# Leaving out TensorE's filler products at the stage boundaries of a two-block network kernel

### Which function is being tuned?

```python
# first block, layer 0 and layer 1
h = gdn_mixer(x, ...)                     # gated delta rule, 8 heads, chunks of 64
x = layer_norm(ALPHA * x + h, ...)
x = layer_norm(ALPHA * x + swiglu(x, w1, w3, w2), ...)
h = s5_mixer(x, ...)                      # complex state space model, 64 groups, then a GLU
x = layer_norm(ALPHA * x + h, ...)
x = layer_norm(ALPHA * x + moe_swiglu(x, ...), ...)          # 8 experts, top 2
# second block
z = rmsnorm(x, g_mix) @ w_in              # short convolution and spatial gating
x = x + concatenate([y_conv, y_sgu]) @ w_out
x = x + hierarchical_moe(rmsnorm(x, g_ffn), ...)             # 4 groups of 8 experts
gate = sigmoid(rmsnorm(x, g_ple) @ w_ple_gate)
x = x + gate * (p @ w_ple_proj)
return rmsnorm(x, g_final)
```

### What does the change do?

All 16 calls of `awake` are left out, with the function: 149 products in all. No other instruction, wait or order of work is touched.

```diff
-        def awake(n, b):
-
-            for _ in range(n):
-                mm(bank[b][:, 0:P], ident, ident)
...
-            awake(4, 5)
             turned_out(0)
-            awake(6, 5)
             projected(0, 0)
             turned_out(1)
...
             projected_split(1, 1, range(2, 4))
-            awake(16, 4)
@@ s5_tensor @@
-                if z == DC - 2:
-                    awake(6, 0)
                 pe.wait_ge(sem("s5_post"), z + 1)
...
             read_out(DC - 2)
-            awake(3, 0)
             glu_rows(0, 0)
             read_out(DC - 1)
...
             logits(1, 1)
-            awake(6, 4)
@@ moe1_tensor @@
-            awake(29, 4)
             pe.wait_ge(dved, M1_DVE[-1, "s3"])
...
-            awake(4, 4)
             for m in range(len(MEMBERS)):
@@ moe2_tensor @@
-                if g == 0:
-                    awake(6, 0)
                 if even:
                     pe.wait_ge(actd, M2_ACT[g - 1, "xh3"])
...
                     pack(g)
-                awake(4, 3)
                 turn(LAST_PACK)
@@ sums_tensor @@
                 ins.then_inc(sem("turned"), 1)
-            awake(17, 0)
@@ the stream of TensorE @@
                 router_sums_tensor(pe)
-                awake(16, 4)
                 turn_half(pe, 1, xres, 0)
-                awake(6, 4)
                 turn_half(pe, 1, xres, 1)
...
                 overflow_tensor(pe, 0)
-                awake(14, 0)
                 turn_half(pe, 4, xres, 0)
-                awake(6, 0)
                 turn_half(pe, 4, xres, 1)
                 pe.wait_ge(sem("xT_ready"), 4 * (TSTAGE[4] + 1) - 2)
-                awake(6, 0)
                 pe.wait_ge(sem("x_rounded"), 4)
```

### What does the profiler show before the change?

The page is one execution under the profiler, slowest core; times in us unless marked ns, Lnnn a source line. Parts: engine busy times, 40 slices in busy tenths (PEclk is TensorE's granted clock), DMA queues, the critical chain, the costliest instruction groups (busy, mean ns, idle before and its releaser), DMA issues.

```text
span 1506.3 us, 24252 instructions
## 1 busy us (share of the span) xinstructions
PE 1427.9 (95%) x10268; PEld 1006.3 (67%) x10268; DVE 843.3 (56%) x1348; ACT 565.4 (38%) x826; POOL 36.5 (2%) x34
## 2 busy tenths in 40 slices
PE   6999999999999989999899988999999999999896
PEld 6988879999988878874588437984443443443435
DVE  5777696899979679940688108772212112121127
ACT  5674246464543447730576003432111110110114
POOL 0000100000030000000000001000000000000001
PEclk9999999999999999999999999999999999999999
DMA  9441035454431239999999994599999999999991
GB/s 349 169 168 59 2 112 213 173 222 170 179 144 59 84 136 419 406 365 415 415 420 375 419 421 163 208 425 375 428 426 429 426 426 427 426 427 427 424 399 44
DMA packets 48354, 443.45 MB, mean 294 GB/s; under 512 B 6768, under 2 KB 7280, under 8 KB 17008
## 3 DMA queue, kind: packets, MB, share of 16 engines
q1 hardware_dynamic: 47088, 438.36, 71.6%
q10 hardware_dynamic: 1152, 3.46, 0.6%
HBM read 440.75 MB, written 1.05 MB: 293 GB/s over the span
## 4 chain that ended last, share of the span: by engine, by line
PE 76%; DVE 11%; DMA 8%; ACT 3%; issue 2%; PEldq 0%; ACTq 0%; PEld 0%; SPq 0%; DVEq 0%
PE psum L239 74%; DMA sb_spare<-moe_up 3%; DMA sb_work<-moe_up 3%; DVE sb_ring_r L1278 2%; DMA sb_work<-moe_last 1%; DMA sb_ring<-moe_last 1%; DVE sb_work L3038 1%; PE psum L2823 1%; PE psum L2228 0%; DVE sb_work L1372 0%; DVE sb_ring_r L522 0%; DVE sb_ring_r L2150 0%; DVE sb_work L1370 0%; DVE sb_work L1371 0%; DMA sb_xT<-x_cols 0%
## 5 line engine op out<-in xcount | busy, mean ns | idle before, releaser
L239 PE MATMUL psum<-sb_work 128*64 128x512 f32 (+13 forms) x3548 | 323.1, 342 | 21.0 <-DVE sb_work L3038 7.8
L239 PEld LDWEIGHTS psum<-sb_work 128*64 128x64 f32 (+5 forms) x3548 | 160.9, 142 | 158.0 <-issue 137.4
L239 PE MATMUL psum<-sb_ring,sb_work 128*64 128x512 f32 (+2 forms) x660 | 158.8, 598 | 11.4 <-DVE sb_work L3038 4.7
L239 PE MATMUL psum<-sb_xT_r,sb_ring_r 128*128 128x256 f32 x512 | 145.2, 285 | 0.0
L239 PE MATMUL psum<-sb_split 128*128 128x512 f32 (+1 forms) x398 | 128.7, 382 | 0.0
L239 PEld LDWEIGHTS psum<-sb_ring,sb_work 128*64 128x64 f32 (+1 forms) x660 | 51.6, 140 | 102.5 <-issue 96.4
L3036 DVE TENSOR_TENSOR sb_work<-sb_work,psum 128x512 f32<-128x512 f32 x16 | 11.0, 688 | 167.8 <-ACT sb_work L2948 167.8
L2948 ACT ACTIVATE sb_work<-psum 128x512 f32<-128x512 f32 x16 | 9.6, 598 | 240.0 <-PE psum L239 240.0
L239 PEld LDWEIGHTS psum<-sb_xT_r,sb_ring_r 128*128 128x128 f32 x512 | 99.1, 194 | 0.3
L3006 DVE SCALAR_TENSOR_TENSOR sb_out_even<-psum,sb_work,sb_out_even 128x512 fp32r<-128x512 f32 x32 | 22.6, 747 | 125.8 <-ACT sb_out_even L2934 125.8
L239 PE MATMUL psum<-sb_split,sb_lnp_r 128*128 128x512 f32 (+1 forms) x260 | 87.8, 376 | 4.1 <-DVE sb_ring_r L2150 3.7
(11 more groups left out here) (511 smaller groups left out, 2890.4 us busy)
## 6 DMA issues: line engine op xcount, KB each, us to landing
sb_work<-moe_up SPq DMA_DIRECT2D x33, 2048.0 KB, 25.8
sb_ring<-moe_wide SPq DMA_DIRECT2D x52, 1024.0 KB, 9.7
sb_ring<-w_dense SPq DMA_DIRECT2D x23, 2048.0 KB, 8.6
sb_work<-moe_wide SPq DMA_DIRECT2D x43, 1024.0 KB, 9.9
sb_ring<-moe_up SPq DMA_DIRECT2D x18, 2048.0 KB, 25.2
sb_work<-moe_down SPq DMA_DIRECT2D x17, 2048.0 KB, 24.0
sb_ring<-ffn_wide SPq DMA_DIRECT2D x14, 2048.0 KB, 7.5
sb_ring<-moe_down SPq DMA_DIRECT2D x9, 2048.0 KB, 25.2
```

The costliest lines, as they stand in the source:

```text
L239: return nc.tensor.matmul(o, lhsT, rhs, start=start, stop=stop, **kw)
```

### How fast was the old version?

| | before |
|---|---|
| time, median of 3 runs (lowest, highest) | 1511.65 us (1509.5, 1512.03) |
| the profiled execution: its time, its span | 1508.06 us, 1506.3 us |
| TensorE (PE) busy | 1427.9 us, 95% |
| VectorE (DVE) busy | 843.3 us, 56% |
| ScalarE (ACT) busy | 565.4 us, 38% |
| mean granted clock of TensorE | 0.991 |
| chain that ended last | PE 76%, DVE 11%, DMA 8%, ACT 3%, issue 2% |
| HBM traffic | 293 GB/s over the span, about 425 GB/s from 1050 to 1460 us |

### What happened to the run time?

Change in run time: +1.2%.

| | before | after |
|---|---|---|
| time, median (lowest, highest) | 1510.58 us (1509.06, 1512.03), 4 runs | 1529.32 us (1525.46, 1534.84), 4 runs |
| ratio, 95% interval | | 1.012 (1.0103 to 1.0137) |
| the profiled execution, its span | 1506.3 us | 1533.1 us |
| mean granted clock in it | 0.991 | 0.964 |
| mean granted clock of the four runs after | | 0.964, 0.972, 0.969, 0.967 |

The kernel became 18.7 us slower by the medians. The execution that was profiled after is the slowest of its four, 1534.84 us, 5.5 us over their median, and the one profiled before, 1508.06 us, was 2.5 us under its own. So of the difference between the two traces some 8 us are not in the medians.

The account below looks back on a forecast made before the run. TensorE was taken to set the pace at stage boundaries only when its operands are there, otherwise waiting for VectorE or ScalarE. 1511.65 us, less 3 gained, plus 9 lost to the clock, gave about 1518 us, range 1509 to 1526.

Parts of the forecast that it names:

- The direction, and that most fillers lay in waits: Whole kernel: slower by over 0.2%, chance 0.73; most of the fillers' 38.8 us lies in waits that stay.
- The gain of 3 us: Shorter path without fillers: at most 2.3 us near 488 us, 1.2 us at 912.65 us, nothing at 547.4 us.
- The loss of 9 us to the lower clock: Products behind idle gaps at 189, 419, 547, 1468 and near 918 us: five slow stretches, two twice as long, 9 us.
- The price of a low stretch: Before 225 us, a stretch at 0.66 of full clock held 30 products against 44: 1.6 us lost per stretch.

Follow-up runs that it names:

- the late ones: Fillers of the second mixture of experts (6 and 4) and the 17 before the last gate left out of the kernel before: 1514.76 us, ratio 1.0024.

### Why was the prediction right in direction and wrong in size?

Predicted were 1518 us (1509 to 1526), some 6 us more than before, and measured 1529.32 us, 18.7 us or 1.2% over the kernel before. The main cause of the 18.7 us is TensorE's granted clock. In the profiled executions it spent about 28 us of the kernel before at the lower level (1.2 GHz) and about 110 us of the kernel without filler, and the products that stayed took 31 us longer. VectorE's and ScalarE's busy time did not change (843.3 to 843.8 us, 565.4 to 565.0 us). That it is the work in the fillers, and not their presence, was tried: with all 149 fillers at their places but one column wide, the kernel took 1541.54 us, 2.0% more than before, at a mean clock of 0.966.

- **The direction, and that most fillers lay in waits: right.** The prediction said that the 38.8 us of filler stand for the most part in waits that stay. Without it TensorE idles 4 to 8 us where the long groups stood, each time until VectorE ends the wait.
- **The gain of 3 us: wrong, small.** The prediction took 2.3 us off for the nine products in the S5 read-out, since they stood with no idle time around them, and 1.2 us for those at 912 us, behind the first mixture of experts. With the read-out's nine left out alone the kernel took 1512.71 us, 0.16% more (-0.01 to 0.33%), not 2.3 us less. A filler with no idle time behind it can still cover a wait: with the nine gone, TensorE waited 1.1 us for VectorE at each of the two places, and the GLU's first product came no earlier. At 912 us the first transposes did start 1.9 us earlier against VectorE's rows in the new kernel, but the copies behind them had to wait until VectorE had normed its other rows, so the next stage's first product came only 0.7 us earlier. Its products then ran at the lower level, and the place came out 0.9 us later.
- **The loss of 9 us to the lower clock: the term that was mis-sized.** With next to no gain beside it, this term came out at about 19 us by the medians (26.8 us in the trace of the slowest execution). The prediction counted five new stretches of about 3.3 us, two of them twice as long, at 1.6 us for 3.3. So it had some 23 us more at the lower level; the trace has 82 us more. Three things were left out. Low stretches at the boundaries were longer: 10 us at 430, 10 at 563, 17 at 932 us. Stretches were counted only where TensorE would idle for 4 us and more, yet with the 57 products of the groups of 3 to 6 left out alone the kernel took 1520.29 us, 0.62% more, half of the whole loss; with no gap over 1.5 us the clock fell before the S5 stage. And about half of the loss in the trace (13 of 26.8 us) lies away from any removed filler.
- **The price of a low stretch: nearly right, somewhat too high.** The prediction priced 3.3 us at the lower level at 1.6 us lost, half its length. Over the whole kernel 26.8 us were lost for 82 us more, a third. The Trainium skill ("TensorE: Matmul & The Clock Gate", section on HAM oscillation) prices a throttled stretch at half its length, and an estimate by it is 41 us here. The trace does not agree, since for part of the low time TensorE waits: of the 10 us at 563 us it waited 5.7 for VectorE's selection of rows, and 2.0 us were lost.
- **What sets the level.** The Trainium skill, on the same page ("TensorE: Matmul & The Clock Gate", Part 1 and the section on HAM oscillation), says that the gate goes by how busy the engine has been, and warns of idle gaps. The trace of the one-column fillers does not agree with the first: TensorE was busy from 560 to 575 us without a break and stood at 0.50. The falls behind idle gaps of 4 to 8 us agree with the second, but a fall also came with no gap over 1.5 us, around two groups of transposes.

What stays open is the half of the loss away from the fillers. Part of it is chance of an execution: all the kernels are the same program up to 188 us, and yet the trace after and four of the six of the experiments lose 2 to 3 us near 135 us, where the clock of the kernel before and of two others did not fall. The two traces compared also lie 8 us further apart than the medians. In the S5 stage the low stretch lasted 3.4 us before, 17 us without any filler, 17 us with the early fillers alone left out (those at the end of the delta rule and before the S5 stage), 10 us with only those around the first mixture of experts left out, which all stand later, and was absent in the two kernels without the short groups and without the late ones. So a single trace can't tell whether a lower clock at one boundary makes later falls likelier, or whether they only came out badly in an execution that was 5.5 us over the median. Left out group by group, in runs of their own, the early fillers cost 0.55% (8.3 us), those around the first mixture of experts 0.60% (9.1 us), the late ones 0.24% (3.6 us), the read-out's 0.16% (2.4 us, not clear of nothing), which is enough for the whole; but the traces of the first two show only 5.0 and 3.6 us at the places themselves.

### What carries over to other kernels?

Filler products in a wait are free only as time; what they buy is the clock of the products behind the wait, here 18.7 us for 39 us of filler mostly off the path. Give filler full width (128 columns held the clock here, one did not), and fill the short gaps too; a filler that doesn't hold the clock is worse than none, since at the lower level it outlasts its wait (12.4 us in place of 6.6). To price such a change, sum the stretches at the lower level over several executions, and don't count the gaps of one.

### What did the runs show of the hardware that was not expected?

- A product of the identity with one column saves next to no time against one with 128. At the lower level 58 one-column instructions took 12.37 us, 0.21 us each, and 22 of full width in the kernel before 4.86 us, 0.22 us each; the full-width ones at the upper level took 0.11 us each (58 in 6.64 us), and the one-column ones 0.12 (12 in 1.40 us at 192 us).
- The lower level lasted through a stretch in which TensorE was busy throughout (480 to 495 us of the kernel with the early fillers left out: 5.00 of 5.00 us busy at 0.50 to 0.52), in a stage of many narrow products, most of them 64 columns wide.
